# The gates' silu moved into the last inverse, w_out's products dealt one by one over the last chain, and the first MLP tile computed ahead of its norm

## The diff under test

1. ScalarE's silu of the gates (`z_all`, all four heads) moves from the step "uw" of the last head to its step level6c; the Silu table is loaded in level6a there as it is for the other heads, and the table with Ln and Exp is loaded behind the first Square of the norm of o.
2. The 52 products of w_out that don't need head 3 and are not done within the inverse are kept in one list (28 of the pools, then 24 of heads 0 to 2) and dealt singly: 3, 3 and 2 to the chain's steps in turn from the first step on, 4 more before head 3's sums, and the rest behind those.
3. VectorE writes x2 times the norm weight (8 tiles, `x2_w`) right behind each third of x2. The two halves of MLP tile 0 are computed on `x2_w`: the gate half ahead of the sum of squares, the value half behind it and the transposes. VectorE then multiplies both results by rstd2 (`up_first`), and the taps of tile 0 read that. Tiles 1 to 21 still use h2.

```diff
--- before.py
+++ after.py
@@ -288,6 +288,9 @@
         res = wT
         y_sb = k_d[1]
         y_sq = v_tok[1]
+
+        x2_w = [beta_m[:, k * WIN:(k + 1) * WIN] for k in range(KT - 1)] + [t1[:, 0:WIN]]
+        up_first = raw[:, 1, 3 * P:3 * P + 2 * WIN].rearrange("p (e t) -> p e t", e=2)
         norm_row = inverse[:, :, :].rearrange("p j t -> p (j t)")
         ba_T = wT
 
@@ -311,7 +314,7 @@
             qk_mm aqk_done qg_done s_mm t1_evac rhs_done lhs_done own_set own_done beta_tabs beta_m_done u_odd y_mm y_upd
             u_mm u_evac w_mm w_evac v_mm v_new_done s_upd_mm s_upd o_mm o_evac
             osq_done osum_mm oln o_r on_done cat_heads pool_step pool_done lin_mm cat_pool
-            out_mm x2_done sq2_done ssum2_mm ln2 rstd2_done live2 h2_done resT_mm res_done
+            out_mm x2_done sq2_done ssum2_mm ln2 rstd2_done normed2 h2_done resT_mm res_done
             up_mm tap0 tap_step gate_silu act_done act_hi_done act_lo_done down_hi_done down_lo_done down_mm y_done y_sq_done y_ln y_r y_out""".split()
         S = {n: sem(n) for n in names}
 
@@ -828,10 +831,13 @@
                             fifth_on_act(h, 1)
                         elif step == "level6a":
                             fifth_on_act(h, 2)
-                        if step in ("level2c", "level6a") and h + 1 < HEADS:
+                        if step == "level2c" or (step == "level6a" and h + 1 < HEADS):
                             act.preload_act_table(ACT.Silu)
                         if step == "level6c":
                             odd_corner(h)
+                            if h + 1 == HEADS:
+                                act.wait_ge(S["dense_evac"], INDEX["z", HEADS - 1, 0] + 1)
+                                act.activation(z_all[:, :, :], z_all[:, :, :], ACT.Silu).then_inc(S["z_silu"], 1)
                         if step == CAT_AT and h + 1 == HEADS:
                             pools_into_cat()
                         if step == SILU_K_AT and h + 1 < HEADS:
@@ -850,10 +856,6 @@
                             act.activation(parity(wT, odd), b3(bank((5, 4)[odd])), ACT.Copy).then_inc(S["w_evac"], 1)
                         if h + 1 < HEADS:
                             silu_v(h + 1)
-                        if step == GATES_AT and h + 1 == HEADS:
-                            act.wait_ge(S["dense_evac"], INDEX["z", HEADS - 1, 0] + 1)
-                            act.activation(z_all[:, :, :], z_all[:, :, :], ACT.Silu).then_inc(S["z_silu"], 1)
-                            act.preload_act_table_set(LN_EXP_SET)
                     elif step == "vT_odd":
                         act.wait_ge(S["v_T_mm"], 2 * (h + 1))
                         if h > 1:
@@ -870,6 +872,8 @@
                 heads = NORM_HEADS[n]
                 flat = o_sq[:, heads, :].rearrange("p h t -> p (h t)")
                 act.activation(o_sq[:, heads, :], o_all[:, heads, :], ACT.Square).then_inc(S["osq_done"], 1)
+                if n == 0:
+                    act.preload_act_table_set(LN_EXP_SET)
                 act.wait_ge(S["osum_mm"], n + 1)
                 act.activation(flat, bank(NORM_BANK)[:, 0:(heads.stop - heads.start) * WIN], ACT.Ln,
                                scale=1.0 / P, bias=eps_b[:, :]).then_inc(S["oln"], 1)
@@ -912,11 +916,12 @@
             make_down_hi(0)
             for g in range(FT):
                 for e in range(2):
-                    act.wait_ge(S["up_mm"], 2 * g + e + 1)
+                    up = bank(up_bank(g, e)) if g else up_first[:, e, :]
+                    act.wait_ge(*((S["up_mm"], 2 * g + e + 1) if g else (S["normed2"], e + 2)))
                     if g >= 3:
                         act.wait_ge(S["act_done"], g - 2)
                     c = COL_FFN_W + (e * FT + g) * FFN_CONV
-                    act.activation(up_c[:, g % 3, e, :], bank(up_bank(g, e))[:, LEAD:WIN], ACT.Identity,
+                    act.activation(up_c[:, g % 3, e, :], up[:, LEAD:WIN], ACT.Identity,
                                    scale=cols[:, c + 2:c + 3], bias=cols[:, COL_FFN_B + e * FT + g:][:, 0:1])\
                         .then_inc(S["tap0"], 1)
                 act.wait_ge(S["tap_step"], 4 * g + 2)
@@ -1305,25 +1310,34 @@
                 dve.tensor_tensor(x2[:, lo:hi, :].rearrange("p m t -> p (m t)"),
                                   x_win[:, lo:hi, :].rearrange("p m t -> p (m t)"),
                                   bank(b)[:, 0:(hi - lo) * WIN], ALU.add).then_inc(S["x2_done"], 1)
+                dve.wait_ge(S["x2_done"], b + 1)
+                for k in range(lo, hi):
+                    dve.tensor_scalar(x2_w[k], x2[:, k, :], cols[:, COL_NORM2 + k:COL_NORM2 + k + 1], None, ALU.mult)\
+                       .then_inc(S["h2_done"], 1)
             dve.wait_ge(S["rstd2_done"], 1)
 
-            dve.tensor_tensor(rstd2[:, 0:LEAD], rstd2[:, 0:LEAD], live[:, :], ALU.mult).then_inc(S["live2"], 1)
-            dve.wait_ge(S["live2"], 1)
+            dve.tensor_tensor(rstd2[:, 0:LEAD], rstd2[:, 0:LEAD], live[:, :], ALU.mult).then_inc(S["normed2"], 1)
+            dve.wait_ge(S["normed2"], 1)
             for k in range(KT):
                 dve.scalar_tensor_tensor(h2[:, k, :], x2[:, k, :], cols[:, COL_NORM2 + k:COL_NORM2 + k + 1], rstd2[:, :],
                                          ALU.mult, ALU.mult).then_inc(S["h2_done"], 1)
 
 
+            for e in range(2):
+                dve.wait_ge(S["up_mm"], e + 1)
+                dve.tensor_tensor(up_first[:, e, :], bank(up_bank(0, e))[:, 0:WIN], rstd2[:, :], ALU.mult)\
+                   .then_inc(S["normed2"], 1)
             for g in range(FT):
                 for e in range(2):
                     c = COL_FFN_W + (e * FT + g) * FFN_CONV
                     y = up_c[:, g % 3, e, :]
+                    up = bank(up_bank(g, e)) if g else up_first[:, e, :]
                     for tap in range(1, FFN_CONV):
                         if tap == 1:
                             dve.wait_ge(S["tap0"], 2 * g + e + 1)
                         else:
                             dve.wait_ge(S["tap_step"], 4 * g + 2 * e + tap - 1)
-                        dve.scalar_tensor_tensor(y, bank(up_bank(g, e))[:, LEAD - tap:WIN - tap],
+                        dve.scalar_tensor_tensor(y, up[:, LEAD - tap:WIN - tap],
                                                  cols[:, c + LEAD - tap:c + LEAD - tap + 1], y, ALU.mult, ALU.add)\
                            .then_inc(S["tap_step"], 1)
                 dve.wait_ge(S["tap_step"], 4 * g + 4)
@@ -1621,11 +1635,6 @@
                     pe.wait_ge(S["dense_evac"], NG)
                 out_part(m, range(HEADS, KT))
 
-            def heads_part(m):
-                if m == 0:
-                    pe.wait_ge(S["cat_heads"], 1)
-                out_part(m, range(HEADS - 1))
-
 
             dense(BA_AT, PASS_END[0])
             pe.wait_ge(S["parts_done"], 3)
@@ -1743,23 +1752,35 @@
                             pools_part(m)
                 dense(10 ** 6, PASS_END[h + 1])
 
-            work = [lambda: None] * NORM_AT + [lambda: norm_sums(0)]
-            work += [lambda m=m: pools_part(m) for m in range(KT) if m not in POOLS_EARLY]
-
-            work += [lambda: None] * (len(CHAIN_STEPS) - CHAIN_LAST - len(work))
-            work += [lambda m=m: heads_part(m) for m in range(KT)]
+            parts = [(m, k) for m in range(KT) if m not in POOLS_EARLY for k in range(HEADS, KT)]
+            parts += [(m, k) for m in range(KT) for k in range(HEADS - 1)]
+
+            def out_parts(n):
+                for m, k in parts[:n]:
+                    if (m, k) == (0, 0):
+                        pe.wait_ge(S["cat_heads"], 1)
+                    out_part(m, [k])
+                del parts[:n]
+
             for n, step in enumerate(CHAIN_STEPS):
                 chain(HEADS - 1, step)
-                for item in work[n:n + 1]:
-                    item()
-            for item in work[len(CHAIN_STEPS):]:
-                item()
+                if n == NORM_AT:
+                    norm_sums(0)
+                out_parts(LAST_FILL[n])
+            out_parts(LAST_FILL[-1])
             norm_sums(1)
+            out_parts(len(parts))
             pe.wait_ge(S["cat_heads"], 2)
             for m in range(KT):
                 last = out_part(m, [HEADS - 1])
                 if m + 1 in [hi for _, hi in OUT_BANKS]:
                     last.then_inc(S["out_mm"], 1)
+            pe.wait_ge(up_in[0], 16)
+            for k in range(KT):
+                pe.wait_ge(S["h2_done"], k + 1)
+                last = pe.matmul(bank(up_bank(0, 0))[:, 0:WIN], ring_up(0)[:, 0, k, :], x2_w[k],
+                                 start=(k == 0), stop=(k == KT - 1))
+            last.then_inc(S["up_mm"], 1)
             for b, (lo, hi) in enumerate(OUT_BANKS):
                 pe.wait_ge(S["sq2_done"], b + 1)
                 for m in range(lo, hi):
@@ -1786,14 +1807,14 @@
             pe.wait_ge(S["x2_done"], len(OUT_BANKS))
             for g in range(FT):
```

(11 more changed lines are left out.)

## The program it belongs to

```python
h = rmsnorm(x, norm1_w); proj = h @ w_in
# gated DeltaNet, 4 heads of 128, chunks of 64; z = the gates' columns of proj
o = chunk_gated_delta_rule(q, k, v, g, beta)      # inverse per chunk, then a chain over the chunks
o_a = rmsnorm(o, onorm_w) * silu(z)
o_b = multiscale_pool(proj[..., c_a:], pool_w, pool_b, pool_scale)
x = x + concatenate([o_a, o_b]) @ w_out           # 1024 x 1024
h = rmsnorm(x, norm2_w)
up = causal_dwconv(h @ w_up, ffn_conv_w) + ffn_conv_b   # 1024 -> 2 * 2816, width 3
gate, val = split(up, 2)
y = rmsnorm(x + (silu(gate) * val) @ w_down, final_norm_w)
```

## The kernel as it stood

| what | us |
|---|---|
| time, median of 2 runs (lowest to highest) | 428.41 (419.52 to 437.31) |
| time of the profiled execution | 418.78 |
| span of the profile's core (core 3, the slowest of 8) | 417.0 |
| TensorE matmuls, busy in the span | 363.7 (87%) |
| weight loads of TensorE (they overlap matmuls) | 308.4 (74%) |
| VectorE busy | 240.2 (58%) |
| ScalarE busy | 180.4 (43%) |
| GpSimd busy | 157.7 (38%) |
| products of w_out, L1613 (x128) | 17.9 |
| products of w_up, L1796 (x704) | 82.4 |
| mean granted clock of the cores | 0.958 to 0.976 |

### Profiler output for the unedited kernel

One profiled execution on the slowest core, in us unless ns is written; L12 is line 12 of the kernel. 1 busy time (PEld: TensorE's weight loads), 2 busy tenths in 40 slices (PEclk: granted clock), 3 DMA queues, 4 the chain that ended last, 5 costly groups with the idle time before them and its releaser, 6 DMA issues.

```text
span 417.0 us, 8850 instructions; the slowest of 8 cores (411.7 to 417.0 us)
## 1 busy us (share of the span) xinstructions
PE 363.7 (87%) x3618; PEld 308.4 (74%) x3618; DVE 240.2 (58%) x530; ACT 180.4 (43%) x321; POOL 157.7 (38%) x184
## 2 busy tenths in 40 slices
PE   0789997969899699897988988889799999999992
PEld 0447866657678567685678976779799999999991
DVE  7798997475935739936588365222444343344333
ACT  3773365216436065351444513521554454444443
POOL 9428356730813705820022320000064444454440
PEclk9999999869989799999899999989999999999998
DMA  7831100000920002100013221599569999999201
GB/s 236 284 130 53 50 2 27 26 2 17 300 90 3 0 2 102 52 2 2 2 56 104 97 64 42 155 303 328 225 210 327 336 338 319 317 315 310 105 2 50
DMA packets 13032, 56.12 MB, mean 135 GB/s; under 512 B 1728, under 2 KB 3008, under 8 KB 9920
## 3 DMA queue, kind: packets, MB, share of 16 engines
q1 hardware_dynamic: 12704, 55.40, 40.1%
q10 hardware_dynamic: 288, 0.16, 0.3%
HBM read 55.03 MB, written 0.52 MB: 133 GB/s over the span
## 4 chain that ended last, share of the span: by engine, by line
PE 58%; DVE 12%; issue 6%; ACT 4%; DMA 1%; DVEq 0%; ACTq 0%
PE ps L1796 19%; PE ps L1497 12%; PE ps L1613 4%; PE ps L1361 2%; PE ps L1363 2%; PE ps L1362 2%; PE ps L1401 2%; DVE kv L401 2%; PE ps L1460 2%; PE ps L1453 2%; PE ps L1573 2%; PE ps L1583 1%; PE ps L1514 1%; PE ps L1664 1%; DMA stage<-in_w_in 1%
## 5 line engine op out<-in xcount | busy, mean ns | idle before, releaser
L640 POOL TENSOR_TENSOR slab_lo<-ring,slab_hi 128x1024 fp32r<-128x1024 f32 x22 | 52.0, 2363 | 103.8 <-ACT slab_hi L909 103.8
L1796 PEld LDWEIGHTS ps<-kv,ring 128*128 128x128 f32 x704 | 82.1, 190 | 2.6 <-issue 0.8
L1796 PE MATMUL ps<-kv,ring 128*128 128x130 f32 x704 | 82.4, 275 | 0.6 <-DVE kv L1313 0.6
L1326 DVE SCALAR_TENSOR_TENSOR raw<-ps,cols,raw 128x128 f32<-128x128 f32 x88 | 30.9, 351 | 54.5 <-ACT raw L919 52.9
L1497 PE MATMUL ps<-xw_hi,slab_hi 128*128 128x512 f32 (+1 forms) x120 | 52.4, 437 | 0.0
L1497 PE MATMUL ps<-xw_lo,slab_hi 128*128 128x512 f32 (+1 forms) x120 | 50.3, 419 | 0.0
L1497 PE MATMUL ps<-xw_hi,slab_lo 128*128 128x512 f32 (+1 forms) x120 | 50.0, 417 | 0.0
L540 POOL TENSOR_TENSOR gam<-gam,beta_m 128x256 f32<-128x256 f32 x16 | 13.7, 883 | 75.2 <-ACT gam L745 75.2
L919 ACT ACTIVATE raw<-ps,cols 128x128 f32<-128x128 f32 x44 | 20.1, 457 | 34.6 <-PE ps L1796 34.6
L401 DVE SCALAR_TENSOR_TENSOR kv<-raw,cols,kv 128x1023 f32<-128x1023 f32 (+2 forms) x24 | 34.0, 1417 | 0.4
L506 POOL TENSOR_TENSOR slab_lo<-stage,slab_hi 128x256 fp32r<-128x256 f32 x24 | 21.2, 915 | 20.2 <-ACT slab_hi L656 19.8
(11 more groups left out here) (294 smaller groups left out, 719.3 us busy)
## 6 DMA issues: line engine op xcount, KB each, us to landing
ring<-in_w_up SPq DMA_DIRECT2D x22, 1024.0 KB, 7.9
ring<-in_w_down SPq DMA_DIRECT2D x22, 512.0 KB, 8.8
stage<-in_w_in SPq DMA_DIRECT2D x20, 512.0 KB, 4.1
big<-in_xT SPq DMA_DIRECT2D x8, 512.0 KB, 12.3
big<-in_w_out SPq DMA_DIRECT2D x1, 2560.0 KB, 14.3
big<-in_w_out SPq DMA_DIRECT2D x1, 1536.0 KB, 10.7
xwn<-in_xT SPq DMA_DIRECT2D x1, 520.0 KB, 3.8
inverse<-in_final_norm_w SPq DMA_DIRECT2D x1, 512.0 KB, 23.4
```

Of the source, the lines that this page charges most:

```text
L640: pool_.tensor_tensor(down_lo[:, g % 2, :], ring_down(g), down_hi[:, g % 2, :].bitcast(F32), ALU.subtract)\
L1326: dve.scalar_tensor_tensor(y, bank(up_bank(g, e))[:, LEAD - tap:WIN - tap], cols[:, c + LEAD - tap:c + LEAD - tap + 1], y, ALU.mult, ALU.add)\
L1796: last = pe.matmul(bank(up_bank(g, e))[:, 0:WIN], ring_up(g)[:, e, k, :], h2[:, k, :], start=(k == 0), stop=(k == KT - 1))
```

## Timing with the edit

The edit saved 0.63% of the run time.

The change makes the kernel 0.6% faster. Its runs have a ratio of 0.9937 to those of the kernel before, with a 95% interval of 0.9917 to 0.9957. That is about 2.6 us of 418.6 (0.0063 x 418.6), where 6.1 us were forecast.

The account below looks back on a forecast made before the run. The prediction took TensorE to bound the kernel, by its work and short waits for ScalarE or VectorE. It summed 3.2 + 1.5 + 1.4 + 1.0 - 1.0 = 6.1 us off 418.8, forecasting 413 us, range 409 to 420.

Parts of the forecast that it names:

- The wait and the slow clock around the gates' silu: From 269.12 to 272.37 us TensorE waits for ScalarE: about 3.2 us go; the clock then holds, 1.5 us.
- The dealing of w_out's products: Around head 3's norm, singly dealt products gain 1.4 us; norm multiplications in short chain steps and late w_out cost 1.0 us.
- The gate half of tile 0 fills the gap: Between w_out's last product (294.96 us) and the MLP (299.16 us), it covers most of TensorE's idle rest: 1.0 us.
- The MLP behind it keeps its length: Behind the changed stretch, the MLP takes as long as before, since TensorE bounds it; no gain or loss counted.
- The strongest way to the other side: x2_w delays x2, its squares and rstd2; TensorE waits 0.5 us at each of 14 chain steps: about 421 us.

Follow-up runs that it names:

- the third part alone: The kernel before with only the change's third part added (first MLP tile computed on x2_w ahead of its norm): 420.84 us, one run.

## Review

### Why the prediction was wrong

The forecast was 413 us, 6.1 us under the kernel before. The sign is right and the size isn't: the change is worth 2.6 us (ratio 0.9937, 0.9917 to 0.9957). **The main cause is the third part of the change, the first MLP tile computed ahead of its norm. It was to earn 1.0 us and costs 3.5 us in five of the eight cores, the one that sets the time among them:** 1.85 us as rstd2 comes later and TensorE stops ahead of w_down's first product, and 1.6 us as the clock falls behind that stop. Without that part, the stretch from the start of the last chain to the end of the span takes 142.7 us; with it, 146.2 us in these five cores and 144.3 us in the other three. Before, it took 148.4 us.

**The wait and the slow clock around the gates' silu, 3.2 and 1.5 us: held.** The prediction said that TensorE waits for ScalarE's two table loads and the silu, and that the slow products behind it go with the wait. With that part alone on the kernel before, the kernel has a ratio of 0.9872 (0.9849 to 0.9894), the wait of 3.15 us is gone, the granted clock of the stretch rises from 0.83 to 1.00, and the stretch shortens by 4.85 us for the 4.7 forecast.

**The dealing of w_out's products, 1.4 us less 1.0 given back: right in sign, and 0.85 us where 0.4 were forecast.** Added to the silu's part it takes another 0.85 us off (143.55 to 142.7), and no run splits its gain from its loss. The 1.52 us for which TensorE stood idle ahead of head 3's products are gone. The chain's steps with two or three products don't leave TensorE waiting: it is busy for 9.78 of the 10 us from 268 to 278 us. The late part of w_out costs little: TensorE waits for it for 0.82, 0.54 and 0.23 us in three of the eight cores in the profile of the change, and for under 0.1 us in the others.

**The gate half of tile 0 fills the gap, 1.0 us: this step failed.** The prediction looked at where the first products of w_up start, and those did start earlier: TensorE was through with the w_up products of tiles 0 and 1 in 10.9 us behind the last product of w_out, where it had taken 11.6. But the next product, w_down's first, needs tile 0's whole chain (norm, tap on ScalarE, four taps on VectorE, silu, product, split), and that chain can start only when rstd2 is known.

rstd2 itself comes 1.94 us later, counted from the start of the last product of w_out (5.70 us against 3.76, the same in all cores). VectorE writes x2_w between its additions, so x2 is complete 1.3 us later, and TensorE computes the gate half ahead of the sum of squares, which starts 2.05 us later. In the kernels without the third part it is 3.76 us throughout.

Behind rstd2 the room to spare is used up. Before, the chain was through 7.0 us behind rstd2 (298.43 to 305.46), and TensorE got there after 8.1 us, so 1.1 us were to spare. In the change TensorE has one half tile less to do behind rstd2, as it has done it ahead, and the value half needs no h2, for which it had waited until 0.7 us behind rstd2. It gets there after 5.5 us (293.23 to 298.72). The chain takes 7.9 us (to 301.12), as tile 0's results now wait for eight multiplications of h2 (2.21 us) ahead of two extra ones by rstd2 (0.48 us), and one tap is held up for 1.8 us. From rstd2 to w_down's first product it is 8.0 us, where it was 8.1, so the 1.85 us that are lost are the delay of rstd2, and the longer chain has kept TensorE from making it up. Work that is moved ahead of the norm fills one gap, delays the norm and uncovers another gap.

**The held tap.** Tile 0's taps read both inputs from SBUF, as the normed results lie there, and the first lasts 2166 ns where the others take 351. It starts 0.34 us behind the start of a GpSimd subtraction that also reads SBUF, and ends 0.15 us behind its end. With the results put back into PSUM under the same subtraction, the four taps took 1.39 us, the stop shrank from 2.50 to 1.14 us, the segment by 1.35 us, and the time was 413.35 us. The Trainium skill, page "SBUF — State Buffer", section "Who interferes with whom", states that a VectorE instruction with two SBUF inputs contends with a GpSimd instruction that reads SBUF, and that the shared ports are an exclusive lock, where the order of issue decides which of the two is blocked. This case's traces agree: the tap, which started second, took about 2166 ns where others took 351, in all eight cores.

**"The MLP behind it keeps its length": this step failed too.** From the first to the last product of w_down it took 102.8 us before and 104.4 us in five cores of the change, with products at 0.43 us where 0.23 is usual. With the stop filled by 11 products that add no result, the first product of w_down was no earlier, but all eight cores took 102.7 or 102.8 us. The prediction had priced exactly this effect at the stop that the change removes, and not at one that it might make.

**The strongest way to the other side** had two halves. The first, that x2_w's multiplications delay x2, its squares and rstd2, came true with 1.94 us at rstd2; the prediction named it and left it out of its sum. The second, a wait of 0.5 us at each of 14 steps of the shortened chain, did not: from the start of the last chain to the last product of w_out TensorE stands idle for 0.2 to 1.0 us in all, and for 5.1 us before. The chain behind rstd2 was not looked at. The 415.8 us of the change lie in the range of 409 to 420 us, but the gain is under half of the forecast one.

What stays open: no run splits the 1.94 us of rstd2's delay between VectorE's multiplications and the order of TensorE's products, and none shows how much of the chain's length is due to the multiplications of h2 ahead of tile 0's. Why the clock fell in some cores and not in others after the same stop isn't settled.

### What to carry to other kernels

When a stage is started earlier, follow the stage to its second consumer: count what TensorE still has to do between the value that everyone waits for (here rstd2) and the first product that needs the result, on both sides, with the chain's length beside it. Count too what the moved work puts ahead of that value, on every engine that it passes. A stop of TensorE is priced with the slow products that can follow it (in 13 of 24 cores here), whether the change removes the stop or makes it. When a result moves from PSUM to SBUF, look for what then has two SBUF inputs on VectorE while GpSimd reads SBUF.

### What the runs showed of the hardware

- A VectorE tap of 351 ns lasted 2164 to 2174 ns, to the end of a GpSimd instruction that had begun before it (0.33 to 0.34 us before), in all 32 core traces of kernels in which tile 0's taps read SBUF twice (the change, profiled on two occasions, the third part alone, and the filled stop). With one input in PSUM it took at most 354 ns.
- After the same stop of 2.50 us the clock fell in only some of the cores: 5 of 8, 4 of 8 and 4 of 8 in the three executions with the stop left empty, and in none of 8 with it filled; in none of 8 either after a stop of 1.14 us. Where it fell, it fell behind the stop, when TensorE was at work again: on core 5 of the change the first product of w_down takes its usual 0.47 us at 301.22 us, and by 302.36 us they take 0.63 us in the timeline, with the granted clock at 0.50 from 303 to 305 us. It cost 1.4 to 1.7 us each time.
